# Order of the forget sums, the last pair's steps, the gates' sigmoids and the bank waits in a hybrid decoder layer

## What was changed

The forget sums' chunk (ff) moves from ahead of the first pair to behind it, and the first pair's norms move four slots earlier against the table's start. The last pair's four score steps stand three slots apart, not two, and its value product follows later. The first three gate tiles of the first branch are copied out of PSUM raw and get their sigmoid in place when the fourth comes. The one counter of natural tiles becomes one for ScalarE and one for VectorE; each waiter asks for the banks that it overwrites, and the first score steps take over the waits for the upper banks. In the first chunk of rv and of out the token tiles of banks 2 and 3 are computed ahead of those of banks 0 and 1, and the wait for the last token tiles stands between them.

```diff
-    out = [("fv", i) for i in range(8)] + [("ff", 0)]
+    out = [("fv", i) for i in range(8)]
     for p in range(PAIRS):
-        out += [("fq", p), ("fk", p)]
+        out += [("fq", p), ("fk", p)] + ([("ff", 0)] if p == 0 else [])
...
-        put(base + 8 * p + 5, "norm", 2 * p)
-        put(base + 8 * p + 9, "norm", 2 * p + 1)
+        late = 4 if p else 0
+        put(base + 8 * p + 5 + late, "norm", 2 * p)
+        put(base + 8 * p + 9 + late, "norm", 2 * p + 1)
+        step = 3 if p == PAIRS - 1 else 2
+        first = base + 8 * p + 18
         for half in range(2):
-            put(base + 8 * p + 23, "fox_pv", 2 * p + half)
+            put(first + 4 * step + 1, "fox_pv", 2 * p + half)
         for j in range(8):
-            put(base + 8 * p + 14 + j // 2 * 2, "fox_score", 8 * p + j)
-            put(base + 8 * p + 15 + j // 2 * 2, "fox_scale", 8 * p + j)
-            put(base + 8 * p + 16 + j // 2 * 2, "fox_turn", 8 * p + j)
+            put(first + j // 2 * step, "fox_score", 8 * p + j)
+            put(first + j // 2 * step + 1, "fox_scale", 8 * p + j)
+            put(first + j // 2 * step + step, "fox_turn", 8 * p + j)
...
-                    if kind == "rv" and i == 0:
-                        pe.wait_ge(tile_dve, count_before(READ_BY_DVE, c))
...
-                    if kind == "out" and i == 0:
-                        pe.wait_ge(tile_dve, count_before(READ_BY_DVE, c))
...
-                if kind == "ff":
-                    pe.wait_ge(nat_read, 8)
+                if kind == "fq" and i == 0:
+                    pe.wait_ge(nat_act, 2)
...
                 if kind == "rk" and i == 0:
-                    pe.wait_ge(nat_read, 16)
+                    pe.wait_ge(nat_act, 6)
...
                     g, kp, kk, half = i // 4, i % 4, q // 2, q % 2
+                    if kind in ("rv", "out") and i == 0:
+                        half = 1 - half
+                        if q == 1:
+                            pe.wait_ge(tile_dve, count_before(READ_BY_DVE, c))
...
+                            if j == 0:
+                                pe.wait_ge(nat_dve, 2)
                             pe.wait_ge(sq_ready, squares_by(j, 0))
...
                         pe.wait_ge(cum_ready, 1)
+                        if j == 0:
+                            pe.wait_ge(nat_act, 4)
+                            pe.wait_ge(nat_dve, 4)
...
+                    if b == 0 and i < LATE_GATES:
+                        run(gate[:, i, :], src, ACT.Copy).then_inc(tile_act, 1)
+                        return
+                    if b == 0 and i == LATE_GATES:
+                        act.wait_ge(tile_act, count_before(READ_BY_ACT, c))
+                        for n in range(LATE_GATES):
+                            run(gate[:, n, :], gate[:, n, :], ACT.Sigmoid).then_inc(late_gates, 1)
                     run(gate[:, i, :], src, ACT.Sigmoid).then_inc(tile_act, 1)
...
-                    cum = fox_k[0:FOX_HEADS, 0, :]
+                    cum = fox_k[0:FOX_HEADS, 1, :]
...
+                    if b == 0 and i == 0:
+                        dve.wait_ge(late_gates, LATE_GATES)
```

More of the change, by code:

```diff
@@ L55 @@
 AHEAD = 2
+LATE_GATES = 3
 NO_ROW = 2048.0
 def chunk_list():
-    out = [("fv", i) for i in range(8)] + [("ff", 0)]
+    out = [("fv", i) for i in range(8)]
     for p in range(PAIRS):
-        out += [("fq", p), ("fk", p)]
+        out += [("fq", p), ("fk", p)] + ([("ff", 0)] if p == 0 else [])
     out += [("g_fox", n) for n in range(KT)] + [("o_fox", n) for n in range(KT)]
@@ L311, in mixing_and_experts @@
         w_used = sem("w_used")
+        late_gates = sem("late_gates")
         tile_act, tile_dve = sem("tile_act"), sem("tile_dve")
-        nat_read = sem("nat_read")
+        nat_act, nat_dve = sem("nat_act"), sem("nat_dve")
         x_sq, x_sum = sem("x_sq"), sem("x_sum")
@@ L417, in chunk_of_norm @@
             if n in FOX_NORMS:
-                return FIRST["fq"] + n
+                return FIRST["fq"] + n + (n >= 2)
             return (FIRST["mk"] - HEAD_TILES * MK_NORMS[0] if n in MK_NORMS else FIRST["mq"] - HEAD_TILES * MQ_NORMS[0]
@@ L690, in _ @@
                         pe.wait_ge(sc_read, n - 1)
+                        if j == 0:
+                            pe.wait_ge(nat_act, 8)
+                            pe.wait_ge(nat_dve, 8)
                         pe.wait_ge(rotated, 2 * h + 2)
@@ L715, in _ @@
                         if j == 0:
-                            pe.wait_ge(nat_read, 20)
+                            pe.wait_ge(nat_act, 10)
+                            pe.wait_ge(nat_dve, 10)
                         pe.wait_ge(normed, normed_by[("norm", MQ_NORMS[h])])
@@ L914, in after_chunk @@
                             act.wait_ge(h_lo, 2 * KT)
-                        run(mv[:, 0, g * 512:(g + 1) * 512], ps[:, SCORE + 2 * g, :], ACT.Copy).then_inc(nat_read, 1)
+                        run(mv[:, 0, g * 512:(g + 1) * 512], ps[:, SCORE + 2 * g, :], ACT.Copy).then_inc(nat_act, 1)
                     else:
@@ L921, in after_chunk @@
                             run(dst[:, tt, g * 512:(g + 1) * 512], ps[:, 4 * g + tt, :], ACT.Copy,
-                                scale=col[:, 1, 2 * tt:2 * tt + 1] if kind == "fv" else 1.0).then_inc(nat_read, 1)
+                                scale=col[:, 1, 2 * tt:2 * tt + 1] if kind == "fv" else 1.0).then_inc(nat_act, 1)
                     return
@@ L1235, in after_chunk @@
                             dve.wait_ge(h_lo, 2 * KT)
-                        nc.vector.tensor_copy(mv[:, 1, g * 512:(g + 1) * 512], ps[:, SCORE + 2 * g + 1, :]).then_inc(nat_read, 1)
+                        nc.vector.tensor_copy(mv[:, 1, g * 512:(g + 1) * 512], ps[:, SCORE + 2 * g + 1, :]).then_inc(nat_dve, 1)
                     elif kind == "out":
@@ L1256, in after_chunk @@
                             if kind == "fv":
-                                nc.vector.tensor_scalar(at, src, col[:, 1, 2 * tt:2 * tt + 1], None, ALU.mult).then_inc(nat_read, 1)
+                                nc.vector.tensor_scalar(at, src, col[:, 1, 2 * tt:2 * tt + 1], None, ALU.mult).then_inc(nat_dve, 1)
                             else:
-                                nc.vector.tensor_copy(at, src).then_inc(nat_read, 1)
+                                nc.vector.tensor_copy(at, src).then_inc(nat_dve, 1)
                     return
```

## The program it belongs to

```python
h = rms_norm(x, norm_mix[l])
rq, rk, rv, rg, fq, fk, fv, ff, mq, g_ret, g_fox, g_mem = split(h @ w_in[l])
log_f = log_sigmoid(ff + b_forget[l])              # 16 heads
cum = cumsum(log_f, axis=1)
# forgetting attention, 16 heads of 64, on normed q and k, causal
logits = q @ k.T * 64 ** -0.5 + cum[t] - cum[s]
fo = softmax(logits) @ fv
y_fox = fo @ w_o_fox[l]
# retention gives y_ret, memory attention gives y_mem
merged = sigmoid(g_ret) * y_ret + sigmoid(g_fox) * y_fox + sigmoid(g_mem) * y_mem
x = x + merged @ w_out[l]
x = x + grouped_moe(rms_norm(x, norm_ffn[l]), ...)  # 16 experts, top 2
```

## The kernel as it stood

| what | before |
|---|---|
| time, median of 3 runs | 1260.37 us (1258.87 to 1260.57) |
| the profiled execution's own time | 1257.89 us |
| its span in the trace | 1256.0 us |
| TensorE busy | 1193.6 us (95%) |
| VectorE busy | 739.1 us (59%) |
| ScalarE busy | 677.0 us (54%) |
| GpSimd busy | 319.9 us (25%) |
| TensorE's share of the chain that ended last | 86% |

### Its profile

How to read it: one execution, slowest core, us unless ns; L and a number is a source line. 1 busy time by engine, 2 the same in 40 slices (tenths; PEclk the granted TensorE clock), 3 DMA queues, 4 the chain that set the end, 5 groups by cost and what they waited for, 6 DMA issues and landing times.

```text
span 1256.0 us, 16582 instructions
## 1 busy us (share of the span) xinstructions
PE 1193.6 (95%) x5559; PEld 946.9 (75%) x5559; DVE 739.1 (59%) x1045; ACT 677.0 (54%) x1033; POOL 319.9 (25%) x278
## 2 busy tenths in 40 slices
PE   6989999999999999999999999999968999999995
PEld 5766666668887777777888787777857888888884
DVE  4746656532322565552456545345357999999994
ACT  5446666662122243444435455633253888888884
POOL 3045554400000253441113443200000222222221
PEclk9999999999999999999999999999979999999998
DMA  6221101103223222122323521123455999999992
GB/s 235 96 71 51 51 34 51 51 34 101 101 87 112 95 76 84 68 87 101 115 84 125 178 84 64 45 77 130 146 216 223 371 383 393 385 382 381 390 384 31
DMA packets 57081, 193.84 MB, mean 154 GB/s; under 512 B 9338, under 2 KB 10106, under 8 KB 56896
## 3 DMA queue, kind: packets, MB, share of 16 engines
q1 hardware_dynamic: 51648, 183.14, 39.5%
q0 software_dynamic: 5088, 9.74, 3.3%
q10 hardware_dynamic: 288, 0.21, 0.1%
HBM read 189.09 MB, written 12.58 MB: 161 GB/s over the span
## 4 chain that ended last, share of the span: by engine, by line
PE 86%; ACT 4%; POOL 3%; issue 3%; DVE 2%; DMA 2%; POOLq 0%; ACTq 0%; SPq 0%; DVEq 0%
PE ps L574 39%; PE ps L780 20%; PE ps L567 11%; PE ps L663 2%; ACT work L847 2%; PE ps L683 2%; PE ps L694 1%; PE ps L707 1%; PE ps L582 1%; PE ps L768 1%; PE ps L731 1%; PE ps L666 1%; PE ps L646 1%; PE ps L556 1%; PE ps L719 1%
## 5 line engine op out<-in xcount | busy, mean ns | idle before, releaser
L574 PE MATMUL ps<-h_split,w_split 128*128 128x512 f32 x1752 | 444.8, 405 | 3.2 <-issue 1.8
L574 PEld LDWEIGHTS ps<-h_split,w_split 128*128 128x128 f32 x1752 | 325.4, 189 | 92.8 <-issue 27.4
L1202 DVE TENSOR_TENSOR w_split<-big,w_split 128x1024 fp32r<-128x1024 f32 x137 | 191.0, 1395 | 172.2 <-ACT w_split L847 171.2
L780 PE MATMUL ps<-h_split,o_split 128*128 128x512 f32 x1152 | 271.1, 392 | 6.2 <-DVE h_split L1464 4.8
L780 PEld LDWEIGHTS ps<-h_split,o_split 128*128 128x128 f32 x1152 | 213.6, 188 | 50.3 <-DVE h_split L1464 5.3
L847 ACT ACTIVATE h_split<-big 128x1024 fp32r<-128x1024 f32 (+1 forms) x200 | 206.5, 1044 | 66.4 <-PE ps L780 33.7
L1464 DVE TENSOR_TENSOR h_split<-big,h_split 128x1024 fp32r<-128x1024 f32 x192 | 228.7, 1221 | 17.5 <-ACT h_split L847 13.4
L847 ACT ACTIVATE w_split<-big 128x1024 fp32r<-128x1024 f32 x137 | 144.2, 1054 | 114.2 <-PE ps L574 57.2
L574 PE MATMUL ps<-o_split,w_split 128*128 128x512 f32 (+1 forms) x768 | 156.7, 363 | 1.1 <-DVE work L1273 0.9
L574 PEld LDWEIGHTS ps<-o_split,w_split 128*128 128x128 f32 x768 | 131.0, 188 | 23.8 <-issue 1.8
L847 ACT ACTIVATE work<-ps 128x512 f32<-128x512 f32 (+1 forms) x96 | 51.3, 540 | 124.3 <-PE ps L574 42.6
(11 more groups left out here) (211 smaller groups left out, 1208.7 us busy)
## 6 DMA issues: line engine op xcount, KB each, us to landing
big<-in_experts SPq DMA_DIRECT2D x192, 512.0 KB, 6.6
big<-in_w SPq DMA_DIRECT2D x137, 512.0 KB, 3.3
big<-in_xT SPq DMA_DIRECT2D x4, 512.0 KB, 7.5
big<-in_x SPq DMA_DIRECT2D x1, 2048.0 KB, 8.0
out_x<-big SPq DMA_DIRECT2D x4, 512.0 KB, 4.0
h<-big SPq DMA_DIRECT2D x4, 512.0 KB, 8.6
work<-in_decay POOLq DMA_DIRECT2D x4, 256.0 KB, 2.9
big<-in_memT SPq DMA_DIRECT2D x1, 1024.0 KB, 5.7
```

The source lines that it names most:

```text
L574: last = mm(out, w[:, k * P:(k + 1) * P], x[:, a, k, :], start=(k == 0 and n == 0), stop=(k == KT - 1 and n == 2))
L780: last = mm(ps[:, first_bank + half, :], x[:, a, kk, :], w[:, half * 512:(half + 1) * 512], start=(kk == 0 and n == 0), stop=(kk == depth ...
L1202: nc.vector.tensor_tensor(w_split[:, 1, c % SPLIT, :], raw[:, c % RAW, :], f(w_split[:, 0, c % SPLIT, :]), ALU.subtract).then_inc(lo_ready, 1)
```

## A guess before measuring

TensorE, busy for 95% of the span, was taken as the bound, so only stops could change. Gains of 1.55 + 3.9 + 1.7 + 4.2 + 0.9 + 1.5 + 0.8 = 14.5 us, less about 1.3, gave 13.2 us: 1247.2 us, range 1244.0 to 1251.5.

## Timing with the edit

Change in run time: -0.64%.

| what | before | changed |
|---|---|---|
| median of 4 runs | 1260.47 us | 1251.86 us (1251.33 to 1253.33) |
| ratio, 95% interval | | 0.9936 [0.9923, 0.995] |
| span in the trace | 1256.0 us | 1249.5 us |
| start of the value product of the pair before the last | 253.67 us | 245.38 us |
| start of the first branch's projection | 301.13 us | 295.61 us |

The change gains 8.6 us, 0.64%, where 13.2 us were forecast; 1251.86 us lies just above the range of 1244.0 to 1251.5. The last three lines of the table are read in the timelines and tell where: at the value product of the pair before the last one the changed kernel is 8.3 us ahead (253.67 - 245.38), at the projection behind the last pair only 5.5 us (301.13 - 295.61), at the output projection 9.6 us (873.40 - 863.84).

What follows compares the result with a forecast made beforehand.

Steps and rivals of the forecast that it cites:

- First token tile and first pair: Start of the kernel: stops of 1.55 and 3.90 us and 1.7 us of slow-clock loss go; up to 1 us may stay.
- Boundaries: Starts of rv, rk and the output projection: stops of 0.9, 1.5 and an estimated 0.8 us go.
- The last pair: Last pair: three stops, 4.2 us in all, from ScalarE's table changes between softmax and the gates' sigmoids, counted as gained.
- the cost that the prediction did name: Last pair: four sigmoids in a row may hold ScalarE's final copies by as much again as the forget sums' up to 1 us.
- Its strongest case against itself: Late forget sums stop the first scores about 10 us, low clock behind; bunched sigmoids stop the last pair; about 1262 us; slower 0.03.
- The time behind the mixing: Everything after the mixing: follows the earlier gains, since it starts when TensorE gets there; no separate size given.

## Looking back

### Why the prediction was wrong

**The bound held.** TensorE sets the time, and what the change removes or adds are single stops. TensorE's busy time hardly moves (1193.6 to 1194.9 us).

**First token tile and first pair: right.** Forecast was that 1.55 us ahead of the first token tile, 3.90 us ahead of the first scores and about 1.7 us of slow clock behind them go, with up to 1 us left because the forget sums come late. Measured: the first and the last are gone, and 1.1 us of stops are left (0.66 + 0.19 + 0.25), of which the 0.66 us go to the forget sums, which end last of what the first scores need (85.67 us, the second norm 84.13). The sums took 8.95 us (76.72 to 85.67), not the 7.1 forecast, since VectorE's operations in them ran longer, the scan 2.20 us instead of 1.21; why is not shown. At the first value product the kernel is 6.5 us ahead (109.04 against 115.53 us), most of the whole gain.

**Boundaries: right.** For the starts of rv, rk (the retention's value and key chunks) and the output projection 0.9, 1.5 and 0.8 us were forecast as gained. No idle time is left there, and from the first branch's projection to the output projection the lead grows by 4.0 us (from 5.5 to 9.6), a little more than the 3.2 forecast.

**The last pair: the step that failed.** The prediction took all 4.2 us of the three stops for ScalarE's table changes as gained (it put all three in the last pair; the first, 1.60 us, is in the pair before). Of the four sigmoids that now run in a row it said that they "may hold the last pair's final copies by as much again", that is up to 1 us. They held something else, and longer: over the stretch with the three stops the lead did not grow by 4.2 us but shrank by 1.0, from 6.5 us (229.89 - 223.38, at the value product two pairs before the last) to 5.5 (301.13 - 295.61, at the first branch's projection). The last step's softmax scaling on VectorE was ready for its turn at 265.85 us and ran at 272.18, behind a weight split for which VectorE had to wait, since ScalarE did a table load of 1.28 us and four sigmoids of 2.1 us ahead of its half of that split. TensorE stopped for 4.43 us and lost another 1.5 us at the lower clock, 5.9 us in all. This one collision is the main cause of the shortfall of 4.6 us (8.6 us gained, 13.2 forecast): with the last pair's steps put back to two slots apart, and nothing else changed, the stop is gone and the kernel takes 1244.50 us, 7 us less than the changed kernel and 16.6 us less than the kernel before on the same chip (ratio 0.9873, where the changed kernel has 0.9936). With the row of sigmoids one chunk later the stop is 1.46 us and the time 1246.48 us; with only VectorE's order turned round at that slot there is no stop ahead of the transposes, 1.28 us at the value product, and 1245.59 us. Those 1.28 us are the cost that the prediction did name, ScalarE's final copies behind the sigmoids. Its strongest case against itself had the sigmoids stop the last pair as well; that half came, and the other half, a long stop for the forget sums, did not.

The stop in its full length needs both parts. A spacing of three slots moves the last scaling from a slot inside a chunk to a chunk's boundary, where the splits stand ahead of it, and the late gates (the first three gate tiles' sigmoids, put off to the fourth's) put their row of sigmoids at that same boundary. The spacing without that row at the boundary, as in the run with the row one chunk later, leaves 1.46 us. With every gate's sigmoid taken at once, but with the spacing, 2.88 us stand there, 1.59 us in the pair before, and the time is 1251.09 us.

The prediction looked for the sigmoids' cost in what stands behind them on ScalarE. The order of VectorE's work can be read in the code, but the prediction didn't lay the last pair's new slots on the chunk boundaries. The Trainium skill, in "PSUM — Partial Sum Buffer", section "Engine vs sequencer instructions", says that the queues of ScalarE, VectorE and GpSimd are strictly first in, first out. The trace agrees: 6.14 us of idle VectorE ahead of the split, with the scaling's inputs ready from 265.85 us on, 5.2 us before the split starts. The Trainium skill, in "ScalarE: Activation LUTs", section "What ACT_TABLE_LOAD costs", gives about 1283 ns for the load and about 1380 ns of drain beside it. The trace shows the 1.28 us; from the last copy's end (266.59 us) to the first sigmoid (267.91) it is 1.32 us in all, so the drain isn't seen here, and the measurement decides.

**The time behind the mixing: nearly right.** The prediction let it follow without change. With a lead of 9.6 us at the output projection the timed gain is 8.6 us and the profiled spans differ by 6.5. The stops there are the same in both traces; the pace of the matmuls behind them isn't. Two groups of matmuls behind such stops, before and then changed:

```profile
941.31 9.29 PE L754 MATMUL ps<-work,big 128*128 128x128 f32 x64 [4.90 <-DVE work L1523]
...
970.51 11.18 PE L780 MATMUL ps<-h_split,o_split 128*128 128x512 f32 x48 [3.19 <-DVE h_split L1464]
```

```profile
932.25 10.22 PE L768 MATMUL ps<-work,big 128*128 128x128 f32 x64 [4.91 <-DVE work L1546]
...
962.36 12.62 PE L794 MATMUL ps<-h_split,o_split 128*128 128x512 f32 x48 [3.19 <-DVE h_split L1487]
```

The stops are equal, and the matmuls behind them take 0.9 and 1.4 us more. Of the five traces of the changed kernel and its variants, which are the same in this part, two take 11.2 us for the second group and three 12.6 to 12.7, behind stops of 2.8 to 3.2 us. So the change does not force it, and it looks like scatter of single executions, though only one trace of the kernel before is there to compare. It takes 2.4 us from the difference between these two traces, which is why the medians carry the result.

### What to carry to other kernels

When work is deferred on one engine to save table loads, look in every other engine's list at what stands behind the first instruction that waits for that engine at the new place, not only at the consumers of the deferred work. Two remedies for the same stops (wider spacing and deferred sigmoids) should be tried apart: here the spacing alone left 4.5 us of stops where 4.2 had been, and the deferral alone, with the old spacing, left none of them and is better than both together by 7 us.

### What the runs showed of the hardware

In these traces a stop of TensorE doesn't always cost only its own length, and stops of the same length don't cost the same each time. Behind a stop of 4.43 us the granted clock was 0.62 for 4 us, that is, for part of the time it was at the lower of its two levels, 1.2 and not 2.4 GHz. Behind a stop of 1.59 us without the late gates six matmuls took 2.91 us, while behind 1.60 us in the same place of the kernel before they took 1.63. Behind a stop of 3.19 us 48 matmuls took 11.18 us in one execution and 12.62 in another.
